# A decoder layer streamed from memory: weight loads of three pieces in a ring of fifteen, for loads of two in a ring of sixteen

## The chip, the cores and the metric

The kernel runs on all 8 cores of one Trainium2 chip. Each core computes 64 of the 512 tokens of the layer and reads all the weights for itself; the cores exchange nothing. The time is that of the slowest core, in microseconds of the device; for the kernel before it is the median of 3 runs. The profile is one further execution, read on its slowest core (core 5) where nothing else is said.

## What is computed

One layer: attention over a sliding window of 128 tokens with grouped keys and a learned sink per head, then a SwiGLU feed-forward, each followed by a residual sum and a layer norm. All numbers are float32.

```
q, k, v = split(x @ w_in)                       # 2048 -> 2048 + 256 + 256
s = q k^T * 64**-0.5 - slope * distance         # window 128, plus a sink per head
x = layer_norm(alpha * x + softmax(s, sink) v @ w_out)
g, u = split(x @ w_gate_up)                     # 2048 -> 2 * 5632
x = layer_norm(alpha * x + (silu(g) * u) @ w_down)
```

## The kernel before

With 64 tokens a core does little arithmetic for each weight, and it reads 176 million bytes of them. They lie in memory as one tensor `w_rows` of 128 rows, one for each partition, in the order in which they are used. The stream is cut into pieces. A piece is 2,048 columns of float32, that is 8 KB in each of 128 partitions, 1,024 KB in all (the last eight, kind `e`, are narrower: 1,536, 1,024 and 512 columns). In order there are 4 pieces for keys and values (`kv`), 16 for queries (`q`), 16 for the attention's output (`o`), then for each of 11 chunks of the feed-forward 8 pieces `gu`, each but the first followed by 4 pieces `d` of the chunk before, and the 8 pieces `e` of the last chunk. That is 164 whole pieces and 8 narrow ones.

`loads_of` joins neighbouring pieces into loads. A load is one DMA of 128 rows, whose length is 8 KB times its pieces. The last four whole pieces (`SINGLES`) and the eight of kind `e` are loads of one piece. The pieces live in a ring `raw` of `RAW` slots; piece i goes to slot i mod `RAW`. The last slot also holds `xh`, the inputs of the 128 tokens ahead of the core's own (the halo), until keys and values are made.

SyncE (SP) issues all loads in order. Ahead of load n it waits for up to three things: that TensorE is done with `kv`, if the load fills the slot of `xh` (`w_used` at 4); that TensorE has used the pieces that lay in the slots (`w_used`, one count for each piece); and that an earlier load has landed (`raw_in`), so that no more than `IN_FLIGHT` columns are on their way, the new load among them (`landed_before`). TensorE takes the pieces in order and waits on `raw_in` at the first piece of each load; the attention's small matmuls are put between pieces at fixed places. VectorE and ScalarE work on the results of TensorE.

After the last piece there is a short end: the moments of the second layer norm, the scaled rows, and three stores.

Of the kernel before, what the change touches and what calls it, by code (L numbers as in the profile page):

```python
# [25 lines left out]
PIECE_COLS = 4 * BANK  # L26
# [39 lines left out]
def loads_of(stream):  # L66
    loads, i = [], 0
    near_end = len(stream) - sum(p.kind == "e" for p in stream) - SINGLES
    while i < len(stream):
        count = 1 if i >= near_end else 2  # L70
        loads.append(Load(i, count))
        i += count
    return loads

def trunk_rows(nc, head_rows, x_halo, ln2_in, w_rows, ff_chunks, out):
# [16 lines left out]

    SUM_END = [END["e", n] for n in range(len(SEGMENTS))]
    GU_END = [END["gu", c] for c in range(FF_CHUNKS)]
    RAW = 16
    LOADS = loads_of(STREAM)
    LOAD_OF = [n for n, load in enumerate(LOADS) for _ in range(load.count)]

    ARRIVED = {}  # L100
    uses = [0] * RAW
    for n, load in enumerate(LOADS):
        uses[load.first % RAW] += 16
        ARRIVED[n] = (load.first % RAW, uses[load.first % RAW])

    IN_FLIGHT = 4 * PIECE_COLS

    FIRST = (Segment(0, 0, BANK), Segment(1, BANK, BANK))
    COLS = [slice(n.at, n.at + n.width) for n in SEGMENTS]
# [17 lines left out]
    def landed_before(n):  # L127

        return min(m for m in range(-1, n) if AT[n + 1] - AT[m + 1] <= IN_FLIGHT)

# [4 lines left out]
    with ExitStack() as ctx:  # L135
        def sb(name, shape, dt=F32, scope=ctx):
            return scope.enter_context(nc.sbuf_tensor(name, shape, dt))

        def sem(name):
            return ctx.enter_context(nc.semaphore(name))  # L140

        raw = sb("raw", [P, RAW, PIECE_COLS])
        ident = sb("ident", [P, P])
# [41 lines left out]
        ring = raw[:, :, :].rearrange("p s c -> p (s c)")  # L185
        xh = raw[:, RAW - 1, :].rearrange("p (k t) -> p k t", t=HALO)

# [13 lines left out]

        raw_in = [sem(f"raw_in{s}") for s in range(RAW)]
        head_in = sem("head_in")
# [656 lines left out]
```

How the kernel before makes its waits and increments, by code:

```python
        @block.sync  # L268
        def _(sp):
            sp.dma_start(head[:, :], head_rows).then_inc(head_in, 16)
            sp.dma_start(xh, x_halo).then_inc(xh_in, 16)
            for n, load in enumerate(LOADS):
                last = load.first + load.count - 1
                if last == RAW - 1:
                    sp.wait_ge(w_used, KV_END + 1)
                if last >= RAW:
                    sp.wait_ge(w_used, last - RAW + 1)
                if landed_before(n) >= 0:
                    place, count = ARRIVED[landed_before(n)]
                    sp.wait_ge(raw_in[place], count)
                at = load.first % RAW * PIECE_COLS
                sp.dma_start(ring[:, at:at + AT[n + 1] - AT[n]], source(n)).then_inc(raw_in[load.first % RAW], 16)
            for made, n in enumerate((1, 0)):
                sp.wait_ge(out_made, made + 1)
                sp.dma_start(out[:, COLS[n]], y_row[:, COLS[n]]).then_inc(out_sent, 16)
            sp.wait_ge(out_sent, 48)
# [1 line left out]
        @block.gpsimd  # L290
        def _(pool):
            nc.gpsimd.memset(ident[:, :], 0.0).then_inc(consts, 1)
            nc.gpsimd.memset(eps[:, :], LN_EPS).then_inc(consts, 1)
            nc.gpsimd.memset(pick[:, :, :], 0.0).then_inc(consts, 1)
            pool.wait_ge(consts, 3)
            nc.gpsimd.affine_select(out=ident[:, :], in_=ident[:, :], compare_op=ALU.not_equal, fill=1.0, base=0,
                                    pattern=[[-1, P]], channel_multiplier=1).then_inc(consts, 1)
```

## Time and profile before

| | kernel before |
|---|---|
| median of 3 runs | 532.94 us (532.91 to 533.77) |
| the profiled execution | 533.88 us |
| its span on the slowest core | 532.1 us (eight cores: 528.7 to 532.1) |
| PE busy | 394.0 us (74%) |
| DVE, ACT, POOL busy | 35.8, 32.2, 23.8 us |
| DMA in the chain that ended last | 96% |
| bytes on the core's DMA engines | 178.66 MB, mean 336 GB/s |

The span runs from the first instruction of the core to its last. The profiled execution took 1.8 us more than its span, and 0.94 us more than the median of the runs. PE is TensorE's matmuls; SPq is the queue of SyncE. The share of DMA is the mean busy share of the core's 16 DMA engines. Megabytes in the rows are millions of bytes, KB are 1,024 bytes.

### The profile page before, as it was taken

Reading aid. Unit: us, or ns where it says so; the run is one execution under the profiler, and the core shown is the slowest. Engines: PE = TensorE matmul, PEld = TensorE weight load, DVE = VectorE, ACT = ScalarE, POOL = GpSimd, SP = SyncE. Lnnn points to the kernel's source line nnn. Section 1 sums busy time; section 2 is a strip of 40 time slices with the busy share of each in tenths; the row PEclk is TensorE's granted clock in tenths of the full one; section 3 lists DMA queues with packets and bytes.
Section 4 is the critical chain, followed back from the end, with each engine's and each line's share of the span. In section 5 each row is a group of like instructions: output and inputs, shape, how many; then the busy total and the mean of one; then the engine's idle time right before and its main releaser. Section 6 shows DMA issues by size and latency. Waiting matters only on the chain.

```text
span 532.1 us, 4188 instructions; the slowest of 8 cores (528.7 to 532.1 us)
## 1 busy us (share of the span) xinstructions
PE 394.0 (74%) x1824; PEld 146.0 (27%) x1824; DVE 35.8 (7%) x115; ACT 32.2 (6%) x81; POOL 23.8 (4%) x42
## 2 busy tenths in 40 slices
PE   5799989976788685786767677666767675686765
PEld 1343434522222331321312223212213122132221
DVE  2001223104000000000000000000000000000003
ACT  0000223300010000000000000000000000000010
POOL 6820000000000000000000000000000000000000
PEclk9999999998988989978898979899888989998999
DMA  8999999999999999999999999999999999999994
GB/s 247 331 344 342 345 347 336 344 347 344 344 339 349 342 341 352 337 346 342 344 341 347 345 342 344 336 345 347 349 340 347 340 350 329 347 341 355 340 337 145
DMA packets 13993, 178.66 MB, mean 336 GB/s; under 512 B 1556, under 2 KB 1812, under 8 KB 3096
## 3 DMA queue, kind: packets, MB, share of 16 engines
q1 hardware_dynamic: 13824, 178.32, 97.5%
q8 instruction: 14, 0.23, 0.2%
q10 hardware_dynamic: 152, 0.08, 0.1%
q14 instruction: 3, 0.02, 0.0%
HBM read 177.87 MB, written 0.52 MB: 335 GB/s over the span
## 4 chain that ended last, share of the span: by engine, by line
DMA 96%; PE 1%; DVE 1%; issue 0%; SPq 0%; DVEq 0%
DMA raw<-in_w_rows 96%; PE ps L605 1%; PE ps L617 0%; DVE y_row L551 0%; DVE y_row L538 0%; SPq L281 0%; PE ps L705 0%; DVEq L135 0%; SPq L271 0%; SPq L270 0%; DVE stats L483 0%; DVE meanvar L486 0%; SPq L283 0%; DVE stats L472 0%; DVE rstd L492 0%
## 5 line engine op out<-in xcount | busy, mean ns | idle before, releaser
L595 PE MATMUL ps<-raw,x1t 128*64 128x512 f32 x704 | 187.0, 680 | 80.6 <-DMA raw<-in_w_rows 79.8
L595 PEld LDWEIGHTS ps<-raw,x1t 128*64 128x64 f32 x704 | 55.6, 154 | 204.5 <-issue 116.5
L605 PE MATMUL ps<-raw,hm 128*64 128x384 f32 (+2 forms) x480 | 78.6, 470 | 31.1 <-DMA raw<-in_w_rows 31.0
L605 PEld LDWEIGHTS ps<-raw,hm 128*64 128x64 f32 x480 | 33.2, 140 | 82.0 <-issue 63.4
L605 PE MATMUL ps<-raw,o_cols 128*64 128x512 f32 x128 | 30.0, 599 | 4.1 <-DMA raw<-in_w_rows 4.1
L516 DVE TENSOR_TENSOR hm<-sg,ps 128x256 f32<-128x256 f32 x11 | 4.6, 422 | 371.0 <-ACT sg L379 371.0
L595 PE MATMUL ps<-raw,head 128*64 128x512 f32 x128 | 29.4, 598 | 0.0
L372 ACT ACTIVATE gu_rows<-ps 128x512 f32<-128x512 f32 x11 | 6.6, 597 | 327.7 <-PE ps L595 327.7
L312 POOL TENSOR_SCALAR bias<-head 64x192 f32<-64x192 f32 x32 | 21.9, 685 | 6.2 <-DMA head<-in_head 3.6
L580 PE MATMUL ps<-raw 128*128 128x512 f32 x32 | 16.6, 668 | 5.5 <-DMA raw<-in_w_rows 5.5
L605 PEld LDWEIGHTS ps<-raw,o_cols 128*64 128x64 f32 x128 | 8.9, 136 | 20.3 <-issue 16.9
L595 PEld LDWEIGHTS ps<-raw,head 128*64 128x64 f32 x128 | 8.5, 136 | 15.1 <-issue 14.9
L617 PE MATMUL ps<-raw,hm 128*64 128x384 f32 (+2 forms) x48 | 8.2, 462 | 3.3 <-DMA raw<-in_w_rows 3.3
L580 PEld LDWEIGHTS ps<-raw 128*128 128x128 f32 x32 | 6.5, 214 | 15.1 <-issue 15.1
L714 PE MATMUL ps<-y_row,pick 4*128 4x512 f32 x8 | 7.2, 1072 | 4.3 <-DMA y_row<-in_ln 4.3
L342 ACT ACTIVATE prob<-prob,negm 128x192 f32<-128x192 f32 x16 | 7.1, 444 | 12.9 <-DVE negm L438 12.9
L585 PE MATMUL ps<-raw,head 128*64 128x256 f32 x64 | 7.8, 385 | 0.0
L705 PE MATMUL ps<-ident,gu_rows 128*128 128x128 f32 x44 | 7.2, 287 | 0.0
L379 ACT ACTIVATE sg<-ps 128x256 f32<-128x256 f32 x11 | 4.2, 384 | 40.0 <-PE ps L705 40.0
L654 PE MATMUL ps<-kt,qt 64*128 64x192 f32 x32 | 6.3, 336 | 0.0
L654 PEld LDWEIGHTS ps<-kt,qt 64*128 64x128 f32 x32 | 5.1, 186 | 3.2 <-issue 3.2
L472 DVE BATCH_NORM_STATS2 stats<-ps 128x6 f32<-128x512 f32 (+2 forms) x5 | 3.0, 592 | 39.3 <-PE ps L605 21.6
(77 smaller groups left out, 106.1 us busy)
## 6 DMA issues: line engine op xcount, KB each, us to landing
raw<-in_w_rows SPq DMA_DIRECT2D x80, 2048.0 KB, 12.1
raw<-in_w_rows SPq DMA_DIRECT2D x4, 1024.0 KB, 10.8
raw<-in_w_rows SPq DMA_DIRECT2D x4, 512.0 KB, 11.5
raw<-in_w_rows SPq DMA_DIRECT2D x2, 768.0 KB, 12.0
raw<-in_x_halo SPq DMA_DIRECT2D x1, 1024.0 KB, 8.7
head<-in_head SPq DMA_DIRECT2D x1, 632.0 KB, 5.6
raw<-in_w_rows SPq DMA_DIRECT2D x2, 256.0 KB, 11.7
out_rows<-y_row SPq DMA_DIRECT2D x1, 256.0 KB, 2.1
```

The lines of the kernel that those rows point to most:

```text
L312: nc.gpsimd.tensor_scalar(bias[half(h), pair, :], dist[half(h), :], -SLOPE[2 * pair + h], None, ALU.mult).then_inc(bias_made, 1)
L342: nc.scalar.activation(prob[:, g % 2, j, :], prob[:, g % 2, j, :], ACT.Exp, bias=negm[:, j:j + 1], accum_out=rsum[:, j:j + 1])
L372: nc.scalar.activation(gu_rows[:, c % 2, :], ps[:, GU_BANKS[c % 2], :], ACT.Copy)\
L516: nc.vector.tensor_tensor(hm[:, c % 2, :, :], sg[:, :, :], ps[:, H_BANKS[c % 2], :].rearrange("p (j s t) -> p j s t", s=2, t=T)[:, :, 1, : ...
L580: nc.tensor.matmul(ps[:, KV_HALO, :], xh[:, k, :], slot[:, columns(b)], start=k == 0, stop=k == KD - 1)
L585: step = nc.tensor.matmul(ps[half(h), KV_OWN, 0:KV_DIM], xo[:, k, :], slot[:, lanes(2 * b + h, KV_DIM)], start=k == 0, stop=k == KD - 1)
L595: step = nc.tensor.matmul(ps[half(h), bank, :], lhs(piece.part, b), slot[:, columns(2 * b + h)], start=first, stop=last)
L605: step = nc.tensor.matmul(ps[half(h), bank, 0:width], lhs, slot[:, cols], start=first, stop=last)
L617: step = nc.tensor.matmul(ps[half(h), bank, 0:width], hm[:, (FF_CHUNKS - 1) % 2, j, :], slot[:, lanes(2 * b + h, width)], start=False, sto ...
L654: step = nc.tensor.matmul(ps[:, ATT_BANKS[g][j // 2], lanes(j % 2, KEYS)], qt[:, g, j, :, :].rearrange("p h t -> p (h t)"), kt[:, g, :], s ...
L705: step = nc.tensor.transpose(ps[:, H_BANKS[c % 2], lanes(j, P)], gu_rows[:, c % 2, lanes(j, P)], ident[:, :])
L714: nc.tensor.matmul(ps[:, SPREAD_BANKS[n % 2], :], pick[:, n // 2, :], ln2_rows[:, columns(n % 2)], start=True, stop=True).then_inc(ln2_spr ...
```

## The change

Loads have three pieces where they had two: rows of 24 KB in place of 16 KB. The stretch that is joined has 160 pieces, which makes 53 loads of three and a last one of one piece, 54 for 80; the twelve loads of one piece behind it stay. The ring has fifteen slots in place of sixteen, so that a load of three never wraps, and `xh` lies in slot 14. Six pieces may be on their way in place of four, which is again two loads.

```diff
@@ loads_of
-        count = 1 if i >= near_end else 2
+        count = 1 if i >= near_end else min(3, near_end - i)
@@ trunk_rows
-    RAW = 16
+    RAW = 15
@@
-    IN_FLIGHT = 4 * PIECE_COLS
+    IN_FLIGHT = 6 * PIECE_COLS
```

On SyncE the start of the program, kernel before (each row is one DMA with the semaphores that it waits for; `raw_in2` is the landing of the load whose first slot is 2):

```order
L283 DMA raw<-in_w_rows 128x4096 x2
L283 DMA raw<-in_w_rows 128x4096 [waits raw_in0]
L283 DMA raw<-in_w_rows 128x4096 [waits raw_in2]
L283 DMA raw<-in_w_rows 128x4096 [waits raw_in4]
L283 DMA raw<-in_w_rows 128x4096 [waits raw_in6]
L283 DMA raw<-in_w_rows 128x4096 [waits raw_in8]
L283 DMA raw<-in_w_rows 128x4096 [waits raw_in10,w_used]
```

and the same place in the changed kernel:

```order
L283 DMA raw<-in_w_rows 128x6144 x2
L283 DMA raw<-in_w_rows 128x6144 [waits raw_in0]
L283 DMA raw<-in_w_rows 128x6144 [waits raw_in3]
L283 DMA raw<-in_w_rows 128x6144 [waits raw_in6,w_used]
L283 DMA raw<-in_w_rows 128x6144 [waits raw_in9,w_used]
```

The first load that also waits for `w_used`, which is here the end of the `kv` pieces, was the eighth (pieces 14 and 15, counted from 0); now it is the fifth (pieces 12, 13 and 14).

On TensorE the `kv` pieces and the first `q` piece, kernel before:

```order
L580 MATMUL ps<-raw 128x512 [waits raw_in0,xh_in,head_in]
L580 MATMUL ps<-raw 128x512 x3
L585 MATMUL ps<-raw,head 64x256 x8
L580 MATMUL ps<-raw 128x512 x4
L585 MATMUL ps<-raw,head 64x256 x8
L580 MATMUL ps<-raw 128x512 [waits raw_in2]
L580 MATMUL ps<-raw 128x512 x3
L585 MATMUL ps<-raw,head 64x256 x8
L580 MATMUL ps<-raw 128x512 x4
L585 MATMUL ps<-raw,head 64x256 x8
L595 MATMUL ps<-raw,head 64x512 [waits raw_in4]
```

and in the changed kernel:

```order
L580 MATMUL ps<-raw 128x512 [waits raw_in0,xh_in,head_in]
L580 MATMUL ps<-raw 128x512 x3
L585 MATMUL ps<-raw,head 64x256 x8
L580 MATMUL ps<-raw 128x512 x4
L585 MATMUL ps<-raw,head 64x256 x8
L580 MATMUL ps<-raw 128x512 x4
L585 MATMUL ps<-raw,head 64x256 x8
L580 MATMUL ps<-raw 128x512 [waits raw_in3]
L580 MATMUL ps<-raw 128x512 x3
L585 MATMUL ps<-raw,head 64x256 x8
L595 MATMUL ps<-raw,head 64x512 x4
```

The matmuls and their order are the same; only the places of the waits for a load moved, from every second piece to every third.

## Rows read from the trace of the kernel before

**Rows 1.** The page's chain that ended last, shares of the span by engine and line.

```profile
DMA 96%; PE 1%; DVE 1%; issue 0%; SPq 0%; DVEq 0%
```

**Rows 2.** Waits of SyncE's queue: us in total, times, longest.

```profile
SPq L281 <- DMA raw<-in_w_rows: 437.4, 79, 7.1
SPq L283 <- DMA raw<-in_w_rows: 36.1, 5, 12.8
```

**Rows 3.** Waits of all engines: us in total, times, longest.

```profile
PE ps L595 <- DMA raw<-in_w_rows: 79.8, 40, 3.7
PE ps L605 <- DMA raw<-in_w_rows: 35.1, 21, 2.8
```

**Rows 4.** The chain in order of time: start us, us, what.

```profile
1.63 15.18 DMA raw<-in_w_rows
...
16.83 12.14 DMA raw<-in_w_rows
...
28.98 12.51 DMA raw<-in_w_rows
...
512.41 11.42 DMA raw<-in_w_rows
...
529.36 0.26 DVE y_row L551
```

**Rows 5.** Stretches of cores 0 and 7; last columns PEclk, DMA share, GB/s.

```profile
core 0: us, PE busy (x) PEld busy (x) DVE busy (x) ACT busy (x) POOL busy (x), PEclk, DMA share, GB/s
40.00:488.00 448.00, 333.10 (x1572) 123.11 (x1570) 27.22 (x95) 27.86 (x74) 0.00 (x0) 0.93 1.00 344
488.00:500.00 12.00, 8.92 (x36) 2.53 (x34) 0.00 (x0) 0.00 (x0) 0.00 (x0) 0.89 0.99 347
500.00:512.00 12.00, 9.65 (x60) 3.87 (x56) 0.42 (x1) 2.47 (x4) 0.00 (x0) 1.00 1.00 339
512.00:521.00 9.00, 6.63 (x36) 1.93 (x32) 1.02 (x2) 0.00 (x0) 0.00 (x0) 1.00 0.99 331
...
core 7: us, PE busy (x) PEld busy (x) DVE busy (x) ACT busy (x) POOL busy (x), PEclk, DMA share, GB/s
40.00:488.00 448.00, 336.68 (x1580) 124.33 (x1578) 27.23 (x95) 27.84 (x74) 0.00 (x0) 0.93 1.00 344
488.00:500.00 12.00, 7.55 (x34) 2.21 (x32) 0.00 (x0) 0.00 (x0) 0.00 (x0) 0.97 0.98 339
500.00:512.00 12.00, 10.93 (x60) 4.18 (x58) 0.42 (x1) 2.47 (x4) 0.00 (x0) 0.89 0.98 337
512.00:521.00 9.00, 6.94 (x38) 2.20 (x36) 1.02 (x2) 0.00 (x0) 0.00 (x0) 1.00 0.99 336
```

**Rows 6.** DMA packets of core 5 in 40:488, in 500:512 and in 512:522.

```profile
DMA packets 10574, 153.96 MB, mean 344 GB/s; under 512 B 1176, under 2 KB 1176, under 8 KB 1176
...
DMA packets 587, 4.10 MB, mean 342 GB/s; under 512 B 66, under 2 KB 66, under 8 KB 153
...
DMA packets 890, 3.33 MB, mean 333 GB/s; under 512 B 100, under 2 KB 100, under 8 KB 890
```

**Rows 7.** TensorE in order of time: start us, us, line, tiles, count [idle before].

```profile
16.95 5.51 PE L580 MATMUL ps<-raw 128*128 128x512 f32 x8 [5.51 <-DMA raw<-in_w_rows]
...
24.26 3.70 PE L580 MATMUL ps<-raw 128*128 128x512 f32 x8
...
38.91 1.95 PE L585 MATMUL ps<-raw,head 128*64 128x256 f32 x16
...
44.12 13.95 PE L595 MATMUL ps<-raw,head 128*64 128x512 f32 x64
...
115.04 3.65 PE L605 MATMUL ps<-raw,o_cols 128*64 128x512 f32 x16 [1.90 <-DMA raw<-in_w_rows]
```

**Rows 8.** DMA issues: out<-in, queue, count, KB each, median us from issue to landing.

```profile
raw<-in_w_rows SPq DMA_DIRECT2D x80, 2048.0 KB, 12.1
...
out_rows<-y_row ACTq DMA_DIRECT2D x1, 64.0 KB, 2.0
```

## The prediction

> **What bounds the kernel now.** I read the page's chain first. It is DMA for 96% of the span [rows 1], so the question is whether the stream of weights ever pauses, and how fast it runs. The waits of SyncE's queue answer the first part: all 84 waits ahead of a load end with the landing of an earlier load, and none with TensorE [rows 2]. The ring is never full; the bound on the pieces that are on their way paces the issues. On its two busiest lines TensorE waits 61 times for weights, 115 us in total, never over 3.7 us [rows 3]. It is the stream's customer, not its brake. The chain in order of time shows three parts [rows 4]. The first load is issued at 1.63 and has landed at 16.81. From there a step of about 12.2 us, issue to landing, covers two loads, so a load of 2 MB lands every 6.1 us, until the last at 523.83. Behind it lie 8.3 us of end, to 532.1.
>
> The stretches of the cores show the rate [rows 5]. From 40 to 488 us a core moves 344 GB/s (344 or 345 on all eight) with its DMA engines busy for 0.99 to 1.00 of the time. No engine runs dry between loads, so a longer queue by itself has nothing to fill. What can change is how fast a busy engine moves bytes, and whether the queue stays full.
>
> **The change, part by part.**
>
> *Row length and number of loads.* There were 80 + 4 + 8 = 92 weight loads; now there are 53 + 1 + 4 + 8 = 66. So 26 loads fewer, 3,328 rows fewer and 26 × 16 = 416 packets of semaphore writes fewer. The bytes are the same. The trace shows no row of 24 KB, so I bound the effect by the shorter rows that it does show. From 40 to 488 us the 10,574 packets are 1,176 small ones (16 for each load) and 9,398 rows for 153.96 MB, 16.4 kB each: loads of 2 MB. From 500 to 512 us the same count gives 521 rows of 7.9 kB: loads of 1 MB. From 512 to 522 us it gives 790 rows of 4.2 kB: loads of about 0.5 MB [rows 6].
>
> The rates for these, on the six cores that stream through all of it (0, 2, 4, 5, 6 and 7; first and last shown [rows 5]), are 344 for the long stretch, and on the average 342.0 from 488 to 500 us (still rows of 16 KB; 339 to 347), 338.8 from 500 to 512 (335 to 342) and 336.3 from 512 to 521 (331 to 340). Two MB (2.097 million bytes) take 6.10, 6.13, 6.19 and 6.24 us. Two loads for one therefore cost 0.09 us against the long stretch, or 0.06 against the neighbouring one. The next halving adds two more loads and 0.045 us, 0.023 each. Times 26 these are 2.4, 1.5 and 0.6 us. I take 1.5: 16 to 24 KB is nearest to the step from 8 to 16 KB, and the neighbour in time is the fairer partner. Both ends stay in the range, and so does nothing at all, since 12 us windows of equal rows differ by 8 GB/s from core to core.
>
> *The start.* The first load has three pieces, so it lands one piece (3.05 us) later, at about 19.9. TensorE stands idle until then anyway (5.51 us before the first matmul on weights [rows 7]) and now begins 3.05 us later. The stream doesn't wait for that: load 1 is issued with load 0, and loads 2 and 3 wait for landings alone. The cost is nothing, unless TensorE's lateness reaches SyncE.
>
> *The halo's slot.* That it can do at one place. The fifth load (load 4, counted from 0; pieces 12 to 14) overwrites `xh` and waits for the end of `kv`. Before, the eighth load did: it was wanted when the sixth had landed, near 47.4 us (16.8 plus five steps of 6.1), and `kv` was over at 40.86 [rows 7]. Now `kv` is over 24.0 us after the first landing (16.83 to 40.86), at 43.9. Load 4 is wanted when load 2 has landed, two steps of 9.15 after 19.9, at 38.2. So SyncE waits 5.7 us for TensorE, with load 5 behind it (which is wanted only at 47.4). Meanwhile load 3 is moving, and its last bytes land at 47.4, 3.4 us after the issue. From issue to landing a store of 64 KB takes 2.0 us in all [rows 8]; the dead time ahead of the first byte is less than that. So at least 1.4 us are left and the term is nothing. This is the thinnest cover in the change: each microsecond beyond it would cost one.
>
> *The ring.* Load n is wanted when load n-2 has landed, and needs that piece 3n-13 is used, while pieces up to 3n-4 have landed. TensorE may lie 9 pieces behind, 27 us; it was 12 pieces, 37 us. Its worst lag now is at the first `q` piece, which starts at 40.9 though it landed at 29.0: 12 us. The first load with this test that matters is load 6 (pieces 18 to 20): it needs piece 5, which ended near 45.9 (44.12 plus an eighth of 13.95 [rows 7]) and will end near 49, and is wanted at about 56.5. After 115 us TensorE waits for weights again [rows 7], so the lag is gone. Cost nothing.
>
> *Coarser arrivals.* A load's three pieces are 5.7 us of matmuls (3.65 for two [rows 7]) in a step of 9.15, so TensorE keeps up. The layer norm between `o` and `gu` begins about 1.8 us later, since the last three `o` pieces come at once; the ring hides that. At the end the stream has the same single pieces as before, so the 8.3 us behind the last landing stay.
>
> *Sum.* The profiled execution took 533.88 us: -1.5 gives 532.4. It stood 0.94 us above the median of the runs, which I put in its place: 532.94 - 1.5 = 531.4 us.
>
> A rule of the Trainium skill would make the first term far larger. "DMA: Bandwidth & Descriptors", section "Anatomy of one DMA — SWDGE (gpsimd) path", gives each DMA a fixed cost of about 2.0 us beside its bytes. An estimate by it is 26 times 2.0, or 52 us. The share of 1.00 speaks against its application to loads that overlap. It is rival 4.
>
> **The rivals.**
>
> 1. *The memory is the limit, and row length is nothing to it* (0.33). For it: all eight cores run at 344 or 345 GB/s for 448 us, as they would behind a shared ceiling, and the rate hardly falls from rows of 7.9 to 4.2 kB. Against: on each of the six cores the rate from 500 to 512 is below 344. Then the gain is 0 to 0.6 us: 532.3 to 532.9, called 532.7. The Trainium skill, "HBM Reference", section "Specifications (TRN2)", puts a core's share at about 358 GB/s when both cores of a pair stream; the 344 agree with such a ceiling.
>
> 2. *The halo's slot makes the stream pause* (0.08), and the kernel is slower. For it: the first eight matmuls of `kv` take 5.51 us where the later eight take 3.70 [rows 7], and TensorE now idles 3 us longer ahead of them. If all four pieces went at the slow pace, `kv` would end 3 × 1.81 = 5.4 us later, and the stream would pause for 5.4 less 1.4 to 3.4 us: 2.0 to 4.0 us, so with the forecast's gain 533.4 to 535.4, without it 534.9 to 536.9. It decides from the point where `kv` ends more than 1.4 to 3.4 us later than I reckon. Against: on all eight cores the pace recovers by the second piece.
>
> 3. *Rows of 24 KB stream worse* (0.12). Nothing in the trace is longer than 16 KB, so the trend could turn. A loss as large as the step below 16 KB is a gain, 0.5%, would be 2.6 us: 535.5. It makes the kernel slower from a rate of 343 GB/s down. Against: the three row lengths that are seen are in order.
>
> 4. *Every load pays a fixed time on the stream* (0.01). If the 2.0 us of the small store were paid by each load, 26 fewer would give 52 us: 481. Against: the pace of 6.1 us for a load of which issue to landing takes 12.1 [rows 4, 8] at a busy share of 1.00 leaves no room for it.
>
> **How the numbers follow.** The forecast, 531.4 us, has 0.46, with a range of its own from 530.0 to 532.3. A difference of 0.2%, 1.1 us, is about what a measurement of this kernel tells from none. Of the forecast's 0.46 some 0.04 lie within that (a gain of 0.6 to 1.1), and rival 1's tail gives 0.02 back to the faster side; with rival 4 faster has 0.45, the same 0.35, and slower 0.20 from rivals 2 and 3. The range for 8 times in 10 goes from 529.8 (2.4 us and the spread of runs) to 534.3, which takes in rival 1 and the mild end of 2 and 3.
>
> **What would show it.** Right: a rate of 345 GB/s or more in the middle on all cores, the last load landing some 1.5 us earlier, the same 8 us behind it, no gap in the DMA row near 45 us, and one wait of SyncE of about 6 us for TensorE. Wrong: a rate of 344 as before (rival 1), DMA share below 1.00 between 43 and 49 us and all later landings shifted by it (rival 2), a lower rate throughout (rival 3). A second wait of SyncE for TensorE would mean that I misjudged the ring.

## The result

The changed kernel takes 534.04 us (median of 22 runs, 532.98 to 537.27), the kernel before 533.30 us (22 runs beside it, 532.67 to 534.82). The ratio is 1.0021, with a 95% interval from 1.0012 to 1.0031: slower by 0.7 us in the medians and by 0.6 to 1.7 us by the interval. I had forecast 531.4 us. The time lies in the range, on the wrong side of the kernel before.

The profiled execution of the changed kernel took 533.45 us with a span of 531.6 us on its slowest core, core 5. It is one of the shorter of the 22. The waits of SyncE's queue (us in total, times, longest) answer to [rows 2]:

```profile
SPq L281 <- DMA raw<-in_w_rows: 446.7, 54, 11.5
SPq L283 <- DMA raw<-in_w_rows: 25.0, 2, 16.5
SPq L283 <- PE ps L585: 6.7, 1, 6.7
```

The third row is new: the one wait for TensorE, which I had put at 5.7 us. The rate answers to [rows 5]; the stretches of cores 0 and 7 (last columns: granted clock, DMA share, GB/s):

```profile
core 0: us, PE busy (x) PEld busy (x) DVE busy (x) ACT busy (x) POOL busy (x), PEclk, DMA share, GB/s
40.00:488.00 448.00, 344.33 (x1585) 124.27 (x1585) 27.21 (x95) 27.86 (x74) 0.00 (x0) 0.90 1.00 345
...
core 7: us, PE busy (x) PEld busy (x) DVE busy (x) ACT busy (x) POOL busy (x), PEclk, DMA share, GB/s
40.00:488.00 448.00, 346.17 (x1588) 124.70 (x1588) 27.22 (x95) 27.84 (x74) 0.00 (x0) 0.90 1.00 346
```

On these two cores 345 and 346 stand in place of 344; on the eight it is 344 to 346, and the two cores with 344 are 3 and 5. In this one execution the middle was a little faster, as forecast. What went wrong is seen before it. The start of the changed kernel, in the timeline of TensorE, VectorE and SyncE on core 5 (start us, us), answers to [rows 7]:

```profile
19.89 6.59 PE L580 MATMUL ps<-raw 128*128 128x512 f32 x8 [9.25 <-DMA raw<-in_w_rows]
...
42.94 1.95 PE L585 MATMUL ps<-raw,head 128*64 128x256 f32 x16
...
44.92 14.32 SPq L283 DMA_DIRECT2D raw<-in_w_rows  x3
```

`kv` begins at 19.89 and is over at 44.89: 25.0 us, where the kernel before took 23.9 (16.95 to 40.86). All of the 1.1 us is in the first eight matmuls, 6.59 us for 5.51; the later groups take 3.70 as before. This is scatter from core to core and not the change: the first eight take 5.11 to 6.61 us on the eight cores of the kernel before, and 5.17 to 6.64 here. SyncE issues load 4 at 44.92. What the DMA engines did meanwhile, on core 5 in stretches of 1 us (packets are counted where they start):

```profile
44.00:45.00 1.00, 1.00 (x12) 0.57 (x8) 0.00 (x0) 0.07 (x1) 0.00 (x0) 1.00 1.13 393
45.00:46.00 1.00, 1.00 (x6) 0.29 (x4) 0.84 (x2) 0.53 (x1) 0.00 (x0) 1.00 0.52 221
46.00:47.00 1.00, 1.00 (x7) 0.28 (x3) 0.00 (x0) 0.00 (x0) 0.00 (x0) 1.00 0.01 0
47.00:48.00 1.00, 1.00 (x7) 0.50 (x6) 0.00 (x0) 0.48 (x1) 0.00 (x0) 1.00 1.19 319
```

From 46 to 47 us not one packet of data starts (the share of 0.01 is semaphore writes). The engines finish load 3 one after another from 45 us on, and the first packets of load 4 come after 47.0, 2.1 us behind the issue. The stream pauses.

It does so on two of the eight cores. From 43 to 49 us the engines of cores 3 and 5 are busy for 0.80 and 0.77 of the time, those of core 4 for 0.94, those of the other five for 0.96 to 1.01. Cores 3 and 5 end `kv` late (first eight matmuls 6.6 us) and are also of those on which the first load lands late (cores 0, 3, 5 and 6, where SyncE issues the next load at 19.6 to 19.8 us; on the other four it is 18.7 to 18.9). They are the two slowest cores of the execution, with spans of 531.6 us; core 6, which shows no pause, is close behind with 531.4. The chain in order of time shows the loss in the landings (start us, us), and answers to [rows 4]:

```profile
28.57 18.35 DMA raw<-in_w_rows
...
46.99 21.76 DMA raw<-in_w_rows
...
68.81 17.96 DMA raw<-in_w_rows
...
506.49 16.91 DMA raw<-in_w_rows
```

Behind it a step of two whole loads takes 17.4 to 18.8 us, 18.2 in the middle; the one behind the pause takes 21.76, some 3.5 us more.

### The profile page after: what moved, and what is told of

Read it like the earlier page. It is cut to its first block, busy times and chain, and to the rows that moved or that the text cites. A ratio compares the mean times of both kernels' runs of the same rounds, so it can differ in the third digit from the quotient of the medians.

```text
span 531.6 us, 4117 instructions; the slowest of 8 cores (528.2 to 531.6 us)
## 1 busy us (share of the span) xinstructions
PE 406.5 (76%) x1824; PEld 147.6 (28%) x1824; DVE 35.9 (7%) x115; ACT 32.2 (6%) x81; POOL 23.8 (4%) x42
## 4 chain that ended last, share of the span: by engine, by line
DMA 98%; DVE 1%; SPq 0%; PE 0%; issue 0%; DVEq 0%
DMA raw<-in_w_rows 98%; PE ps L617 0%; SPq L283 0%; DVE y_row L551 0%; DVE y_row L538 0%; DVEq L135 0%; SPq L281 0%; SPq L271 0%; SPq L270 0%; DVE stats L483 0%; DVE meanvar L486 0%; DVE stats L472 0%; DVE rstd L492 0%
## 5 line engine op out<-in xcount | busy, mean ns | idle before, releaser
L595 PE MATMUL ps<-raw,x1t 128*64 128x512 f32 x704 | 192.6, 698 | 77.2 <-DMA raw<-in_w_rows 76.4
L605 PE MATMUL ps<-raw,hm 128*64 128x384 f32 (+2 forms) x480 | 84.5, 498 | 20.0 <-DMA raw<-in_w_rows 20.0
L605 PEld LDWEIGHTS ps<-raw,hm 128*64 128x64 f32 x480 | 35.3, 150 | 76.4 <-issue 53.5
L605 PE MATMUL ps<-raw,o_cols 128*64 128x512 f32 x128 | 31.5, 627 | 3.2 <-DMA raw<-in_w_rows 3.2
L595 PE MATMUL ps<-raw,head 128*64 128x512 f32 x128 | 31.0, 626 | 0.0
L580 PE MATMUL ps<-raw 128*128 128x512 f32 x32 | 17.7, 704 | 9.2 <-DMA raw<-in_w_rows 9.2
L595 PEld LDWEIGHTS ps<-raw,head 128*64 128x64 f32 x128 | 8.8, 141 | 15.8 <-issue 15.6
L617 PE MATMUL ps<-raw,hm 128*64 128x384 f32 (+2 forms) x48 | 8.2, 462 | 2.8 <-DMA raw<-in_w_rows 2.8
L585 PEld LDWEIGHTS ps<-raw,head 128*64 128x64 f32 x64 | 4.2, 136 | 4.9 <-issue 3.2
## 6 DMA issues: line engine op xcount, KB each, us to landing
raw<-in_w_rows SPq DMA_DIRECT2D x53, 3072.0 KB, 18.2
```

What stands on the lines that cost most here:

```text
L580: nc.tensor.matmul(ps[:, KV_HALO, :], xh[:, k, :], slot[:, columns(b)], start=k == 0, stop=k == KD - 1)
L585: step = nc.tensor.matmul(ps[half(h), KV_OWN, 0:KV_DIM], xo[:, k, :], slot[:, lanes(2 * b + h, KV_DIM)], start=k == 0, stop=k == KD - 1)
L595: step = nc.tensor.matmul(ps[half(h), bank, :], lhs(piece.part, b), slot[:, columns(2 * b + h)], start=first, stop=last)
L605: step = nc.tensor.matmul(ps[half(h), bank, 0:width], lhs, slot[:, cols], start=first, stop=last)
L617: step = nc.tensor.matmul(ps[half(h), bank, 0:width], hm[:, (FF_CHUNKS - 1) % 2, j, :], slot[:, lanes(2 * b + h, width)], start=False, sto ...
```

## The experiments

The chips differ by up to 1.6 us in the median of the kernel before, so each kernel is compared by its ratio to the kernel before on the same chip; all ratios have their 95% interval.

**Without the pause, in two ways.** First the halo in a tile of its own, and no wait for `kv`:

```diff
+        halo_in = sb("halo_in", [P, PIECE_COLS])
-        xh = raw[:, RAW - 1, :].rearrange("p (k t) -> p k t", t=HALO)
+        xh = halo_in[:, :].rearrange("p (k t) -> p k t", t=HALO)
...
-                if last == RAW - 1:
-
-                    sp.wait_ge(w_used, KV_END + 1)
```

> The changed kernel with the halo's inputs in an 8 KB tile of their own, so that the fifth load no longer waits for the end of kv. Theory A (the halo's slot): loads of three pieces stream about 0.4% faster through the middle, worth 1.5 to 2 us, and the pause near 45 to 48 us takes this back on the slowest cores. Then this kernel stands 2 us under the changed one, near 531.5, ratio to the kernel before 0.996 to 0.997, no drop in the DMA share between 43 and 49 us. Theory B (the pause costs nothing lasting, and TensorE's lower granted clock or the coarser arrivals make the changed kernel slow): no change from the changed kernel, ratio 1.001 to 1.003.

Then the halo where it is, but a first load of one piece and a second of two:

```diff
-        count = 1 if i >= near_end else min(3, near_end - i)
+        count = 1 if i >= near_end or i == 0 else 2 if i == 1 else min(3, near_end - i)
```

> The changed kernel with a first load of one piece and a second of two, then loads of three; the halo stays in the last slot. TensorE starts kv about 6 us earlier (near 13.7 us), so kv ends near 38.7, when the load that needs the slot is wanted. Theory A: SyncE waits under 1 us for TensorE, no pause, about 531.5, as with the halo apart. Theory B: 1.001 to 1.003 of the kernel before, as the changed kernel.

Measured: 0.9996 (0.9986 to 1.0007) and 0.9997 (0.9984 to 1.0009). The pause is gone in the first, where nothing waits for `kv`. In the second the wait for `kv` is 0.3 us on core 1, 2.6 and 3.0 us on cores 6 and 7, whose granted clock was 0.81, and not there on the five others; I had expected under 1 us. The profile of the second shows no pause either: from 43 to 49 us the share is 0.93 or more on every core. These are the stretches of the first one on its slowest core, 6 (on all its cores the share from 43 to 49 us is 0.98 to 1.02), and behind them those of the changed kernel on its slowest core, 5:

```profile
43.00:46.00 3.00, 3.00 (x24) 1.44 (x20) 0.84 (x2) 0.60 (x1) 0.00 (x0) 1.00 0.95 344
46.00:50.00 4.00, 4.00 (x20) 1.63 (x20) 0.55 (x1) 0.48 (x1) 0.00 (x0) 1.00 1.04 362
```

```profile
43.00:46.00 3.00, 3.00 (x23) 1.57 (x24) 0.84 (x2) 0.60 (x1) 0.00 (x0) 1.00 0.84 311
46.00:50.00 4.00, 4.00 (x22) 1.58 (x20) 0.55 (x1) 0.48 (x1) 0.00 (x0) 1.00 0.77 264
```

The loss can be read from all eight cores together. From 40 to 70 us they move on the average 344 GB/s in the kernel before, 344 in each of these two kernels, and 336 in the changed kernel. Eight in 344 over 30 us is 0.7 us, by estimate. Part of it is lost after the pause: from 50 to 70 us the changed kernel's cores move 328 to 345 GB/s, 334 on the average, where the kernel before has 343, with engines that are busy for the whole time. Why they are slower there is not shown.

Both theories missed a part. The loss against the kernel before goes with the pause, as A has it. But no gain appears: A had expected 0.996 to 0.997. Rows of 24 KB, with the ring of fifteen and the coarser arrivals that come with them, are worth nothing that can be measured here. B is out: these kernels keep the coarse arrivals, and the profiled run of the first had a granted clock from 0.837 to 0.877 where the changed kernel's had 0.903 to 0.911, without being slower.

**A longer queue alone.** The kernel before with `IN_FLIGHT = 6 * PIECE_COLS`.

> The kernel before (loads of two pieces, ring of 16) with six pieces on their way in place of four. Theory C (what speeds the middle is the longer queue, not the longer rows): 0.3 to 0.4% faster, ratio 0.996 to 0.997. Theory A: the queue never ran dry, ratio 1.000 within 0.001, 344 GB/s in the middle.

Measured 1.0000 (0.9991 to 1.0010), 343 to 344 GB/s from 60 to 488 us. C is out.

**Row length and number of loads.** The kernel before with loads of one piece (`count = 1`):

> The kernel before with every load of one piece, rows of 8 KB, four pieces on their way, ring of 16. Theory A (a cost of 0.06 to 0.09 us for each load and its 128 rows, as I took it from the end of the stream): 80 loads more cost 4.6 to 7.5 us, ratio 1.009 to 1.014, 339 to 341 GB/s in the middle. If the rate does not depend on row length or number of loads: 1.000 within 0.001.

Measured 1.0155 (1.0137 to 1.0173): 8.3 us for 80 loads more, 0.10 us each. My price from the end of the stream (0.06 to 0.09) was a little low for this step. Then loads of three pieces whose runs in a partition are cut to 8 KB, by slots set 64 bytes apart, on top of the kernel with the halo apart:

```diff
-        raw = sb("raw", [P, RAW, PIECE_COLS])
+        raw = sb("raw", [P, RAW, PIECE_COLS + 16])
...
+                sp.dma_start(raw[:, at:at + load.count, 0:width],
+                             source(n).rearrange("p (s c) -> p s c", c=width)).then_inc(raw_in[at], 16)
```

> The kernel with the halo apart, its slots set 64 bytes apart, so that one DMA still brings three pieces but writes three runs of 8 KB in each partition. Loads of one piece cost 1.55% (8.3 us for 80 loads and 10,240 rows more). Theory L (the cost goes with the length of the runs): ratio 1.013 to 1.016, 3.11 us a piece. Theory N (it goes with the number of DMAs, their semaphores and their issues): 0.999 to 1.001, 3.055 us a piece.

Measured 1.0110 (1.0092 to 1.0128): far above what theory N allows, and short of the 1.013 to 1.016 of theory L. And loads of four pieces, rows of 32 KB, ring of 16, eight pieces on their way, halo apart:

> Loads of four pieces, rows of 32 KB, eight pieces on their way, ring of 16, the halo apart: 40 loads. The step from 8 to 16 KB gave 1.55% and that from 16 to 24 KB about 0.1%. Theory S (the rate is flat from 16 KB on): 0.999 to 1.001, about 3.05 us a piece. Theory D (each longer row saves a bit more): 0.997 to 0.999. If the smaller distance of 8 pieces in the ring counts: above 1.001, with waits of SyncE for TensorE near 57 us.

Measured 1.0033 (1.0015 to 1.0050). The DMA packets from 60 to 488 us of single pieces, of the cut rows, of three pieces and of four, one row of each kernel:

```profile
DMA packets 19854, 144.69 MB, mean 338 GB/s; under 512 B 2205, under 2 KB 2205, under 8 KB 2205
```

```profile
DMA packets 18504, 145.66 MB, mean 340 GB/s; under 512 B 736, under 2 KB 736, under 8 KB 736
```

```profile
DMA packets 6742, 147.07 MB, mean 344 GB/s; under 512 B 752, under 2 KB 752, under 8 KB 752
```

```profile
DMA packets 5076, 147.68 MB, mean 345 GB/s; under 512 B 561, under 2 KB 561, under 8 KB 561
```

Without the small packets these are runs of 8.2, 8.2, 24.6 and 32.7 kB. Of the 1.55% that single pieces cost, some 1.1% follow the length of the runs, with the number of DMAs as low as in the changed kernel; the remaining 0.45% (by estimate, the two intervals being 0.36% wide each) are what 106 more DMAs cost. Above 16 KB the rate is flat within what one profile tells: 344 with two pieces, 344 with three, 345 with four. The loss of four pieces is therefore not in the rate. In its profile it is not at the start or in the ring either: from 40 to 70 us the eight cores move 344 GB/s, and SyncE never waits over 1.9 us for TensorE. It shows at the end. On the slowest core, 0, the chain in order of time leaves the loads at 500.5 us, and from there it is TensorE's matmuls until 528.1:

```profile
475.94 24.57 DMA raw<-in_w_rows
500.51 0.04 issue
500.56 9.86 PE ps L593 x32
...
519.66 8.43 PE ps L615 x48
```

In the changed kernel's first profile the chain is the loads' until 523.40. The granted clock was 0.72 to 0.81 in this stretch of core 0. One profile does not tell how much of the 1.0033 this is.

**A larger dose of the pause.** The halo in slot 11, so that load 3 waits for `kv` (`RAW - 4` for `RAW - 1` in both places):

> The changed kernel with the halo's inputs in slot 11 of the ring in place of slot 14, so that the fourth load (pieces 9 to 11) waits for the end of kv; it is wanted 9.2 us earlier than the fifth. A larger dose of the suspected pause: SyncE waits about 15.9 us for TensorE (29.0 to 44.9), the third load ends at 38.2, and the first bytes come about 2.3 us after the issue at 44.9, so the engines stand for about 9 us. Theory A2: every microsecond of it is paid, ratio 1.016 to 1.019. Theory B2 (the stream makes a pause good, since the cores of a pair share the memory): well below that.

Measured 1.0187 (1.0165 to 1.0210), 10.2 us in the medians, somewhat more than my 9. The wait on the slowest core, 4, was 15.5 us. Its engines stood for 7.4 us, from 39.5 to 46.9, and from 50 to 70 us they moved 316 GB/s where 343 is usual, which is 1.6 us more by estimate. So standing engines are paid in full, and something on top.

Here all eight cores stand when load 3 is issued, and the time from issue to first packet can be read on each. It falls in two groups. Core 4 issues at 44.76 and moves nothing until 46.9; its neighbour in the pair, core 5, issues at 42.76 and moves from 43.7 on:

```profile
core 4: us, PE busy (x) PEld busy (x) DVE busy (x) ACT busy (x) POOL busy (x), PEclk, DMA share, GB/s
44.70:46.90 2.20, 2.20 (x13) 0.61 (x7) 0.84 (x2) 0.60 (x1) 0.00 (x0) 1.00 0.00 0
...
core 5: us, PE busy (x) PEld busy (x) DVE busy (x) ACT busy (x) POOL busy (x), PEclk, DMA share, GB/s
42.70:43.60 0.90, 0.90 (x8) 0.29 (x4) 0.73 (x2) 0.60 (x1) 0.00 (x0) 1.00 0.00 0
43.60:44.60 1.00, 1.00 (x6) 0.11 (x2) 0.12 (x1) 0.00 (x0) 0.00 (x0) 1.00 1.48 393
```

In each pair one core takes 2.2 to 2.3 us (0, 2, 4 and 7) and the other 0.9 (1, 3, 5 and 6). The first four are also those on which the first load lands late. Why the two differ is open.

**The changed kernel again,** beside the dose and later beside the kernel with the halo apart:

> The changed kernel itself, unaltered, on the same chip as the next three. The kernels without the pause stood at 0.9996 and 0.9997 of the kernel before. Theory A2 (the pause at the halo's slot costs what the longer rows save and more; the longer rows save only about 0.05% to 0.1%): ratio 1.001 to 1.003, 1 to 1.5 us over the kernel with the halo apart, and in the profile the cores whose kv ends late show the pause between 45 and 48 us. Theory B2 (the first result was the chip's or the runs' scatter and the changed kernel has no loss): 0.999 to 1.001.

> The changed kernel beside the one with the halo apart. Theory A2: 1.0015 to 1.003 of the kernel before, 0.2 to 0.3% over the one with the halo apart. If they come out alike, the pause is made good elsewhere and the loss has another cause.

> The kernel with the halo apart, this time on one chip with the changed kernel of the next run. The two differ in the wait at the halo's slot alone. Theory A2 (the pause is the changed kernel's whole loss): 0.9985 to 1.0005 of the kernel before.

Measured 1.0020 (1.0006 to 1.0033) and 1.0009 (0.9998 to 1.0021) for the changed kernel, 1.0001 (0.9988 to 1.0014) for the halo apart; on their common chip the medians are 535.45 and 534.69 us. The two intervals overlap, since both carry the scatter of the kernel before. Compared directly, twelve times with twelve, the means are 0.72 us apart, or 0.14%, with a 95% interval of 0.3 to 1.2 us: the changed kernel is slower, and by less than the 0.2 to 0.3% that I had expected. Plain means over all measurements are 1.0017 for three of the changed kernel and 0.9998 for three without the pause (two of the halo apart, one of the small first loads): a difference of 0.19%, 1.0 us.

The profile of the second repeat is less clear. From 43 to 49 us the share is 0.89 on core 3 and 0.94 or more on the others; the slowest core is 1 (535.0 us), whose engines were hardly idle there (0.95) and which moved 302 GB/s from 50 to 60 us. From 40 to 70 us the eight cores moved 332 GB/s on the average, and 343 in the kernel with the halo apart beside it.

The first repeat shows one thing that sets the size. On its slowest core, 6 (535.8 us), the start of TensorE:

```profile
28.48 4.49 PE L580 MATMUL ps<-raw 128*128 128x512 f32 x8
...
46.26 2.33 PE L585 MATMUL ps<-raw,head 128*64 128x256 f32 x16
```

SyncE's wait there, and the stretches around it:

```profile
SPq L283 <- PE ps L585: 10.0, 1, 10.0
```

```profile
45.00:50.00 5.00, 5.00 (x27) 2.09 (x25) 0.84 (x2) 0.60 (x1) 0.00 (x0) 0.81 0.14 59
50.00:60.00 10.00, 10.00 (x42) 3.37 (x40) 0.55 (x1) 0.48 (x1) 0.00 (x0) 0.81 0.94 312
```

**The ring.** The kernel with the halo apart, with 12 and with 9 slots:

> Halo apart, loads of three, ring of 12 slots in place of 15: TensorE may lie 6 pieces (18 us) behind in place of 9. Its lag at the first q piece is about 15 us when kv begins 3 us later. If the ring's size costs nothing, as the prediction had it: the same as the halo apart within 0.1%. If the shallower ring is part of the changed kernel's loss: more than 0.2% over it, and waits of SyncE for TensorE of several us between 45 and 110 us.

> Halo apart, loads of three, ring of 9: TensorE may lie 3 pieces (9 us) behind, less than its lag of about 15 us after kv. Load 3 is wanted near 29 us and needs piece 2, which ends near 39; the third load has landed at 38.2. So the stream must pause here in any theory, by about 3 us there and more at the next loads while TensorE works off kv, 10 to 25 us in all (ratio 1.02 to 1.05). It bounds where the ring begins to cost.

Measured 1.0011 (0.9991 to 1.0031), its median 0.1 us above the halo apart on the same chip (534.82 for 534.69), and 1.0131 (1.0100 to 1.0162). With nine slots SyncE waits 43 us for TensorE on core 5, and the stream runs at 275 GB/s from 28 to 60 us:

```profile
SPq L281 <- PE ps L593: 21.3, 8, 10.3
...
SPq L281 <- PE ps L603: 12.0, 7, 3.9
...
SPq L281 <- PE ps L583: 10.1, 1, 10.1
```

```profile
28.00:60.00 32.00, 32.00 (x146) 12.85 (x144) 1.39 (x3) 1.08 (x2) 3.42 (x5) 1.00 0.81 275
```

So the sixteenth slot is not missed: with fifteen and the halo apart SyncE never waits over 0.5 us for TensorE. With twelve it waits up to 2.4 us, and though the median is the same, four of the twelve runs took 537.3 to 538.0 us, where none of the halo apart took over 535.75. A cost of twelve slots in some runs is not excluded; with nine it is plain. The 6.4 us in the medians for nine slots were less than the 10 to 25 that I had expected.

## Why the prediction was wrong

*The halo's slot* is the step that failed. The prediction said that at least 1.4 us of cover were left and that "the term is nothing". It measured about 1.0 us in the median. The cover was 3.4 us less 2.0, and three things ate it. `kv` took 25.0 us and not 24.0 on core 5. The 5.51 us of the first eight matmuls [rows 7] were one core's value; they take 5.1 to 6.7 us, whatever the idle time ahead of them (4.9 to 6.2 us in the kernel before, 8.0 to 9.4 in the changed kernel, 1.6 to 3.4 with the small first load). So rival 2's reason for a later end, the 3 us more of idle time, is not borne out. The cover shrank to about 2 us (44.92 to 46.92, when load 3 had landed). From the issue to the first packet it takes 2.1 to 2.3 us on one core of each pair, this one among them, and 0.9 on the other; I had read the 2.0 us of a whole small store [rows 8] as an upper bound, and for this load it was none. And a load has landed when its last engine is done, while others run dry earlier, here from 45 us. Rival 2 named this pause, with a chance of 0.08, and put the decisive point at an end of `kv` 1.4 to 3.4 us later than reckoned. On core 5 it came 1.0 us later (44.89 for 43.9), and the stream paused.

*Row length and number of loads* failed in size: 1.5 us forecast, nothing measured, -0.7 to +0.4 us by the interval of the first kernel without the pause. The step from 8 to 16 KB is real (8.3 us) but says nothing of the next: from 16 KB on no gain is seen. That half is rival 1, at 0.33. I had weighed the case as one of these two or the other; both came, and their sum was slower.

*The ring* held: no long wait of SyncE for TensorE but the one at the slot (in the changed kernel's first profile no other is over 0.7 us, on any core), and no loss with fifteen slots. *Coarser arrivals* and *the start* held too: TensorE begins 2.9 us later (19.89 for 16.95), with no cost but the one through the slot. The end kept its length: the last step of the chain ends at 523.40 (506.49 and 16.91), with 8.2 us behind it. Rival 3, a worse rate with 24 KB, and rival 4, a fixed time for every load, did not come.

Why the loss is not 3.5 us, as the chain's step would have it, the profiles show in part. The pause comes on some of the cores only, and from 43 to 50 us core 5 moved 284 GB/s for 344, which is 1.2 us by estimate. And what one core of a pair does not use, the other can. In the changed kernel from 43 to 46 and from 46 to 50 us, each counted from the core's own start, first core 3, where the stream pauses, then its neighbour, core 2:

```profile
core 3: us, PE busy (x) PEld busy (x) DVE busy (x) ACT busy (x) POOL busy (x), PEclk, DMA share, GB/s
43.00:46.00 3.00, 3.00 (x24) 1.52 (x24) 0.84 (x2) 0.60 (x1) 0.00 (x0) 1.00 0.80 279
46.00:50.00 4.00, 4.00 (x22) 1.62 (x20) 0.55 (x1) 0.48 (x1) 0.00 (x0) 1.00 0.85 283
...
core 2: us, PE busy (x) PEld busy (x) DVE busy (x) ACT busy (x) POOL busy (x), PEclk, DMA share, GB/s
43.00:46.00 3.00, 3.00 (x17) 1.05 (x13) 0.84 (x2) 0.72 (x2) 0.00 (x0) 1.00 0.99 328
46.00:50.00 4.00, 4.00 (x20) 1.53 (x21) 0.55 (x1) 0.37 (x1) 0.00 (x0) 1.00 0.97 406
```

From 46 to 50 us core 2 moves 406 GB/s while core 3 moves 283. The sum, 689, is twice 344.5. The Trainium skill, "HBM Reference", section "Specifications (TRN2)", says that two cores of a domain share its bandwidth; the trace agrees, with 689 GB/s for the two. But from 43 to 46 us the sum is 607, so the neighbour does not take up all that is left. How much of the pause the pair makes good later, and how much was luck of the runs in the faster middle (344 to 346 GB/s from 60 to 488 us in the first profile, 343 to 345 in the second repeat), I can't separate.

## What to carry to other kernels

When the granularity of a stream is made coarser, follow each slot with a second user, not the ring on average: the wait moves to an earlier load, and the work that frees the slot starts later. Count the cover from the first engine that runs dry, and take off the time from issue to first byte. Read both on all the cores, since a cover that one core shows can be missing on the next. A gain from doubling a row says little of the next step; measure a longer row in the middle of the stream before pricing it.

## What the runs showed of the hardware

- From 60 to 488 us loads with runs of 8 KB stream at 338 to 341 GB/s on a core, with 16, 24 and 32 KB at 343 to 346, when all eight cores stream. At the same number of DMAs, cutting runs of 24 KB to 8 KB costs 1.1%.
- A core whose neighbour pauses moves 406 GB/s, with the same rows and the same queue. With the halo in slot 11, core 1 moves 393 GB/s from 43 to 50 us, while its neighbour, core 0, stands until 46.0. So the 344 are a share of a common limit and not the pace of the core's own engines.
- From the issue of a load of 3 MB to its first packet pass 2.2 to 2.3 us on one core of each pair and 0.9 on the other, on idle engines (halo in slot 11); on core 5 of the changed kernel it was 2.1. The Trainium skill, "DMA: Bandwidth & Descriptors", section "Latency and other measured facts", has about 0.6 us to the first byte on this path; here the trace does not agree, and the trace decides.
- TensorE's first eight matmuls on weights took 5.1 to 6.7 us on every core of every kernel here, with from 1.6 to over 9 us of idle time ahead and no order by it. The later groups took 3.70 us at a granted clock of 1.00 and 4.49 at 0.81.
